# Hybrid conv and attention layer on 8 cores: the order of the first loads and who waits for which of them

**Profile.** One profiled execution on the slowest core, in us unless ns is written; L12 is line 12 of the kernel. 1 busy time (PEld: TensorE's weight loads), 2 busy tenths in 40 slices (PEclk: granted clock), 3 DMA queues, 4 the chain that ended last, 5 costly groups with the idle time before them and its releaser, 6 DMA issues.

```text
span 2388.9 us, 55275 instructions; the slowest of 8 cores (2366.1 to 2388.9 us)
## 1 busy us (share of the span) xinstructions
PE 2251.5 (94%) x19712; PEld 1064.0 (45%) x19712; DVE 1032.6 (43%) x1715; ACT 1677.0 (70%) x2001; POOL 579.3 (24%) x741
## 2 busy tenths in 40 slices
PE   5989899999999989999999999999999999999996
PEld 2444444444444434444444444444444444434342
DVE  3535554545445364334224424432442442553633
ACT  3258788878987778778788878878888887322311
POOL 1422323323233331241014013101401310321301
PEclk9999999999999989999999999999999999999998
DMA  9766868577577956776636554564555455363543
GB/s 220 206 157 166 213 157 217 138 192 198 145 201 170 209 142 163 200 157 196 210 106 176 180 169 127 169 205 121 159 177 168 131 174 177 113 216 120 169 140 107
DMA packets 174023, 403.95 MB, mean 169 GB/s; under 512 B 19936, under 2 KB 52192, under 8 KB 173632
## 3 DMA queue, kind: packets, MB, share of 16 engines
q1 hardware_dynamic: 127008, 274.64, 38.8%
q0 software_dynamic: 46752, 125.78, 22.0%
HBM read 364.47 MB, written 77.86 MB: 185 GB/s over the span
## 4 chain that ended last, share of the span: by engine, by line
PE 81%; DMA 5%; issue 5%; ACT 4%; DVE 3%; POOL 1%; SPq 1%; DVEq 0%; ACTq 0%; POOLq 0%
PE pbig L1207 81%; ACT s_pt L1379 2%; DMA s_xs<-xT 2%; DMA s_kv<-kv_s 1%; DMA s_u<-u_s 1%; ACT L1379 1%; DVE s_hT L1185 1%; DVE s_x L1185 1%; SPq L1966 1%; DMA s_wr<-wd_b 1%; DVE s_tmp L1184 0%; ACT s_rstd L1379 0%; DMA s_kq<-kq_s 0%; DMA s_xh<-xh 0%; DMA wd_b<-w_down 0%
## 5 line engine op out<-in xcount | busy, mean ns | idle before, releaser
L1379 ACT ACTIVATE s_pt<-pbig,s_tb 128x1024 bf16<-128x1024 f32 x1024 | 1084.9, 1111 | 201.5 <-PE pbig L1207 199.3
L1207 PE MATMUL pbig<-s_h,s_wr 128*128 128x512 bf16 x2816 | 674.9, 382 | 12.7 <-DVE s_sa L1185 7.6
L1207 PEld LDWEIGHTS pbig<-s_h,s_wr 128*128 128x128 bf16 x2816 | 251.9, 98 | 316.6 <-issue 69.8
L1207 PEld LDWEIGHTS pbig<-s_kv,s_pt 128*128 128x128 bf16 x8192 | 293.2, 98 | 138.5 <-issue 102.9
L1207 PE MATMUL pbig<-s_qr,s_kv 64*128 64x512 bf16 x2048 | 321.7, 386 | 33.8 <-ACT s_pt L1379 30.5
L1207 PE MATMUL pbig<-s_kv,s_pt 128*128 128x65 bf16 x8192 | 334.3, 195 | 0.5 <-DVE s_atok L1184 0.5
L1185 DVE SCALAR_TENSOR_TENSOR s_sa<-s_th,pbig 128x512 f32<-128x512 f32 x176 | 120.7, 686 | 375.3 <-ACT s_th L1379 375.1
L1184 POOL TENSOR_TENSOR s_ssA<-s_ssA,s_sqr 128x512 f32<-128x512 f32 x112 | 151.8, 1355 | 477.1 <-ACT s_sqr L1379 475.2
L1207 PE MATMUL pbig<-s_actA,s_wr 128*128 128x512 bf16 x1024 | 244.8, 380 | 4.6 <-DMA s_wr<-wd_b 4.6
L1379 ACT ACTIVATE s_th<-pbig 128x512 f32<-128x512 f32 (+1 forms) x212 | 126.0, 594 | 161.9 <-PE pbig L1207 159.1
L1207 PEld LDWEIGHTS pbig<-s_qr,s_kv 64*128 64x128 bf16 x2048 | 73.8, 94 | 260.8 <-issue 257.4
(11 more groups left out here) (146 smaller groups left out, 2297.4 us busy)
## 6 DMA issues: line engine op xcount, KB each, us to landing
s_kv<-kv_s SPq DMA_DIRECT2D x288, 258.0 KB, 3.9
s_wr<-wg_b SPq DMA_DIRECT2D x88, 512.0 KB, 4.4
s_wr<-wu_b SPq DMA_DIRECT2D x88, 512.0 KB, 5.3
s_wr<-wd_b SPq DMA_DIRECT2D x128, 352.0 KB, 3.5
s_xs<-xT POOLq DMA_DIRECT2D x44, 512.0 KB, 7.0
s_u<-u_s POOLq DMA_DIRECT2D x32, 540.0 KB, 12.4
s_x<-xT POOLq DMA_DIRECT2D x32, 512.0 KB, 8.4
yT<-s_x SPq DMA_DIRECT2D x28, 512.0 KB, 4.8
```

What stands on the lines that cost most here:

```text
L1207: ins = eng.matmul(out, lhsT=lhsT, rhs=rhs, start=start, stop=stop, **kw)
L1379: eng.activation(out=out, in_=in_, func=func, **kw).then_inc(sems[u.sem], 1)
```

**Timings so far.**

- median of three runs: 2383.61 us (2380.52 to 2385.87)
- the profiled execution: 2390.45 us
- span of its slowest core (core 1): 2388.9 us
- spans of all 8 cores: 2366.1 to 2388.9 us
- mean granted clock of the cores: 0.976 to 0.983
- TensorE matmul: 2251.5 us busy, 94% of the span
- ScalarE: 1677.0 us, 70%
- VectorE: 1032.6 us, 43%
- GpSimd: 579.3 us, 24%
- HBM read and written by the core: 364.47 MB and 77.86 MB

**Reference program.**

```python
h = rmsnorm(x, g_mix_pre)                        # x (4, 8192, 1024) float32
proj = h @ w_in                                  # columns [GLU value | GLU gate | q | k | v | f]
a_val, a_gate, q, k, v, f_logit = split(proj)
u = a_val * sigmoid(a_gate)
conv_out = silu(layernorm(causal_depthwise_conv(u, width 31)))
log_f = log_sigmoid(f_logit + b_forget)          # 8 heads of 64
attn = forgetting_attention(q, k, v, log_f)      # causal, logits plus the cumulated log_f
x = x + rmsnorm(concat(conv_out, attn) @ w_out)
h = rmsnorm(x)
x = x + rmsnorm((silu(h @ w_gate) * (h @ w_up)) @ w_down)   # D_FF 2816
```

**Change tried.** The pieces of chunk 1 wait until the first half of K's weights has landed (SyncE's row then holds back all behind them). K's weights are loaded as two halves of 256 columns with a semaphore each, and both wait for `x0` piece 5, that is for 6 of the 8 pieces of chunk 0. V's weights wait for the same piece. The K groups 0 and 1 wait for the first half, 2 and 3 for the second. The planner is told of all of it, of a wait of chunk 2's pieces behind chunk 1's too, and half the time for each half.

```diff
@@ def x_piece
-        P.dma(q, ("x", i, g), (q + ("_xsb" if i in X_OTHER else "_xs"), g), 262144, [("hs", b, 2 * g), ("hs", b, 2 * g + 1)])
+        P.dma(q, ("x", i, g), (q + ("_xsb" if i in X_OTHER else "_xs"), g), 262144, ([("wk", 0)] if i == 1 else [("x", 1, 3)] if i == 2 else []) + [("hs", b, 2 * g), ("hs", b, 2 * g + 1)])
@@ def p_stream
         P.dma("pool", ("wf",), "wf", 32768)
-        P.dma("pool", ("wk",), "wk", 1048576)
         for g in range(8):
             P.dma("sp", ("x0", g), ("xs0", g // 2), 131072, batch=2)
         P.dma("sp", ("vecs",), "small", 43008, batch=3)
+        for g in range(2):
+            P.dma("pool", ("wk", g), ("wk", g), 524288, [("x0", 5)], half=True)
         P.add("pool", ("ones",), 0.5)
-        P.dma("pool", ("wv",), "wv", 1048576, [("x0", 3)])
+        P.dma("pool", ("wv",), "wv", 1048576, [("x0", 5)])
@@ def p_kv
-            b = yield from group(("kp", i, hp), 8, lambda ks: [("wk",)] + [("hs", i, k) for k in ks])
+            b = yield from group(("kp", i, hp), 8, lambda ks: [("wk", hp // 2)] + [("hs", i, k) for k in ks])
@@ TensorE, kind "kp"
-                e.wait_ge(*on("wk"))
+                e.wait_ge(*on("wk", hp // 2))
@@ GpSimd
             elif kind == "wk":
-                eng.dma_start(out=winKV[:, :, 0:512], in_=win_d[:, :, C_K:C_V]).then_inc(s, 16)
+                g, = idx
+                e.wait_ge(*on("x0", 5))
+                eng.dma_start(out=winKV[:, :, 256 * g:256 * g + 256], in_=win_d[:, :, C_K + 256 * g:C_K + 256 * g + 256]).then_inc(s, 16)
             elif kind == "wv":
-                e.wait_ge(*on("x0", 3))
+                e.wait_ge(*on("x0", 5))
@@ SyncE, kind "x"
+                if i == 1:
+                    e.wait_ge(*on("wk", 0))
```

**Effect.** The edit hardly moved the run time (+0.37%).

The changed kernel takes **2393.03 us** (median of 7 runs, 2387.46 at the lowest) where the kernel before takes 2383.61: a ratio of **1.0037**, 95% interval 1.0023 to 1.0051, that is 5.5 to 12.2 us more. Measured once more beside two of the experiments it was 1.0033 (1.0004 to 1.0062). The forecast was 2392.0 us in a range from 2381.5 to 2397.5. The profiled execution takes 2395.75 us, its slowest core is core 3 with a span of 2394.2 us (2367.1 to 2394.2 over the cores). Ratios leave out executions that were disturbed, on either side; medians quoted by themselves do not.

What follows compares the result with a forecast made beforehand. It took TensorE's matmuls, 81% of the span, to bound the kernel. V's weights landing at 40.5 us gave T + 20.5 - 52.63 = +8.4 us at K of chunk 1; 2383.6 + 8.4 = 2392.0 us, range 2381.5 to 2397.5.

Steps and rivals of the forecast that it cites:

- T: Time when V's weights have landed at the start; forecast 40.5 us, between bounds of 37.8 and 44.2.
- T + 17.7: Start of K of chunk 1 on TensorE: 8.2 + 1.9 + 6.8 + 0.8 us behind the landing of V's weights.
- Both starts at the low clock: TensorE restarts slowly after idling, at V of chunk 0 and at K of chunk 1; 2.8 us each.
- I cost the splitting at nothing: Loading K's weights as halves was to keep 0.147 MB/us and cost nothing, at most 1.2 us.
- the 0.065 us a packet excludes that: Bound on K's split weights: 0.065 us a packet rules out 29 us, leaving at most 8.4 against 7.2 us.
- the 1.3 MB that were left: K's and V's weights still to load when chunk 1 starts flowing at 17.5 us; 20.3 us at 0.064 MB/us.
- For the slowest engine 2.7 of 6.4 us were taken: V's landing: the last DMA engine was 6.4 us behind before; T was taken near the middle of 37.8 and 44.2.
- +8.4 us: Delay of K of chunk 1, T + 20.5 - 52.63, carried to the kernel's end; +5.7 and +12.1 by T's bounds.
- I find nothing there that gives the time back: Behind K of chunk 1 order and waits stay the same, so the 8.4 us carry to the end.
- Early weights: Rival: V's weights land at about 31 to 32, K of chunk 1 comes 3.6 us earlier, faster; chance 0.10.
- No idling, T about 35 to 36, no measurable change: Rival: TensorE hardly idles ahead of V, the clock stays up, K of chunk 1 at 53.7, +1 us; chance 0.17.
- The break-even: V's weights landing at 32.1 us would leave K of chunk 1 neither earlier nor later than before.

Runs made afterwards that it cites:

- e3: The changed kernel with K's weights in one load again, chunk 1's pieces waiting for the whole of it; ratio 0.9997 to the kernel before.
- e15: The changed kernel measured once more without an edit; ratio 1.0033 to the kernel before.
- e12: Kernel before with K's weights behind piece 3 of chunk 0, chunk 2 behind V's weights, chunk 1's squares behind chunk 0's root; K of chunk 1 at 44.5, no ratio given.
- e16: e12 with one more wait: the GLU's weights are issued only when chunk 2 has landed; ratio 0.9996 to the kernel before.
- e11: Changed kernel with K's weights whole behind piece 3 of chunk 0, chunk 2 held until V's weights are in, convolution weights built later; ratio 0.9979 to the kernel before.
- e14: Kernel before with only K's weights, whole, put behind piece 3 of chunk 0; 10 us late at the convolution, no ratio given.

**Why the prediction was right, and where its steps were not.**

**The mechanism.** Right: V's weights became the wait ahead of V (6.20 us), and the order behind V decides what a given landing T is worth. T + 17.7 was predicted for K of chunk 1; on core 3 it is 57.09 - 39.2 = 17.9 behind the landing, 16.9 in the mean. Both starts at the low clock came: 8 matmuls in 3.57 and 16 in 6.16 us, with a granted clock of 0.54 in the 5 us around each, near the lower level of 1.2 GHz (columns as in the earlier trace rows):

```profile
38.00:43.00 5.00, 3.63 (x9) 1.31 (x10) 0.00 (x0) 1.01 (x2) 0.00 (x0) 0.54 1.07 226
...
55.00:60.00 5.00, 3.91 (x34) 1.91 (x35) 1.71 (x5) 2.38 (x7) 0.89 (x1) 0.54 0.87 230
```

**The step that failed: "I cost the splitting at nothing", with at most 1.2 us.** The halves went at 0.110 MB/us on core 3 and 0.102 in the mean, not at 0.147. With K's weights whole, in e3, V's weights land 4.2 us earlier, of which some 2.3 belong to the rate and 1.9 to chunk 1 being released later, by the estimate given there. The 0.147 MB/us of the earlier trace rows was taken from a stretch of mixed packets (0.76 MB in 1264, 0.6 KB each, 0.065 us a packet); here a packet took 115.2% x 16 x 5 / 1084 = 0.085 us. The bound "the 0.065 us a packet excludes that" took a duration of another stretch for a constant. The stretch of the earlier trace rows also was one in which the other cores loaded less: the same queue moved 0.06 to 0.61 MB on them in those 5 us, against 0.76; whether that is why its packets were faster is not shown. The Trainium skill, page "DMA: Bandwidth & Descriptors", section "Bandwidth", gives as its rule to batch DMAs to at least 1 MiB, which the prediction set aside. It points the right way: e3's whole load is the better one.

**Other terms were off, and two of them cancelled.** (1) Chunk 0 was to be in at 10.4; it was in at 13.5 on core 3 (its last squares run at 13.59), which is 2.1 MB in 11 us, 0.19 MB/us and not 0.27. K's weights were issued at 12.67, not 9.4, and chunk 1 at 21.6, not 16. K of chunk 0 began at 23.4 instead of 21. (2) Beside chunk 1 the weights were to get 0.064 MB/us. From 21.6 to 39.2 GpSimd's queue moved 1.62 MB, 0.092 MB/us (the last bit of it s_winQ), so the 1.3 MB that were left took about 14 us instead of 20.3:

```profile
q0 software_dynamic: 1993, 1.62, 64.5%
q1 hardware_dynamic: 909, 2.48, 45.2%
```

(3) For the slowest engine 2.7 of 6.4 us were taken. When V's weights were in, the queue had moved 2.28 MB since 10 us, 0.18 more than the two weights: 2 us at 0.092 MB/us, about what was taken. So T came to 39.2 against 40.5 because chunk 1 left 5.6 us later than forecast and the rest then went 6 us faster; that these two cancelled is luck.

**The size.** +8.4 us was forecast for K of chunk 1 with its low clock. With the measured T of 39.2 the same sum gives +7.1, and core 3 against core 1 shows 57.09 + 6.16 - 3.61 - 52.63 = +7.0. In the means over the cores it is +5.6 (second half of K of chunk 1), since core 3 stands 1.8 us behind its mean there and core 1 only 0.4. So part of the agreement of 8.4 with the time's 8.8 us is chance. The first convolution is 4.5 and 3.6 us later in the two profiles of the changed kernel, the end 8.8 and 7.9 us by the ratios. The interval of the second measurement (1 to 15 us) holds 4.5 us, that of the first (5.5 to 12.2) just does not. The two profiled executions differ by 5.3 us (2395.75 and 2390.45). And in the mean over the spans of all eight cores, where the slowest does not decide alone, e15 ends 6.1 us (standard error 1.3) behind the kernel before in the executions that its ratio uses, near the 5.1 of its K of chunk 1, and e3 2.4 us (0.9), near its 2.3. So the loss of the start is found again at the end; what the slowest core adds to it, some 2 us, stays open.

**"I find nothing there that gives the time back"** holds for a loss: K of chunks 2 and 3 are 5.6 and 4.9 us late. It does not hold for a gain, as e12 and e16 show: behind chunk 1 lie the loads of chunks 2 and 3 and the store of V, and in these two runs they did not come earlier with it.

**The rivals.** Early weights did not happen in the changed kernel, but e11 reaches T = 31.5 with the same order of sum, K and V. The rival had -3.6 us there; the second 16 matmuls of K of chunk 1 start 0.6 us earlier, the first convolution 2.7, and no gain in time is measurable. "No idling, T about 35 to 36, no measurable change" is e3: T = 34.6 and 0.9997. Its "the clock stays up" did not hold, as the first 16 matmuls of K of chunk 1 took 5.82 us on e3's core 0. The break-even is the part that held best. The rule T - 32.1 gives +2.5 for e3 and -0.6 for e11, where +2.3 and -0.6 were seen at the second 16 matmuls of K of chunk 1; for the changed kernel's mean it gives +6.7, and +5.6 was seen.

**What to carry to other kernels.**

When loads are the bound at the start, list for each stall what becomes late next, and price the two orders apart: the rows that a planner lays from new waits can cost more (10.3 us here, with the old loads) than the new loads give back (4.7). Before splitting a load, measure the rate of the very row length that results, under the traffic that it will have; and follow a gain to the first buffer that is freed by a store, since a queue that is full anyway takes an early start back.

**What the runs showed of the hardware.**

- Casting loads by GpSimd's queue, with SyncE's idle, means over the eight cores from 16 to 20 us: 0.102 MB/us in the changed kernel and 0.113 in e15 with 0.5 KB packets, 0.130 in e3 with 1 KB packets (all by what is written). In e12, a little later and with 0.42 MB of SyncE's beside it, the 1 KB packets reach 0.145.
- Beside SyncE's loads the same queue gets 0.064 MB/us before, 0.078 in e14 and 0.092 in the changed kernel, of 0.23 to 0.25 for both. The Trainium skill, page "DMA: Bandwidth & Descriptors", section "Queues, rings and completion order", says that each engine goes round its queues packet by packet. The profile's packets, which need not be the ones that the page means, do not come one for one: 918 of GpSimd's beside 554 of SyncE's in e14, 1993 beside 909 in the changed kernel.
- Casting loads that GpSimd issues into idle queues begin late: on core 3 of the changed kernel they were issued at 12.67, and 0.01 MB had moved by 16. In the mean over the cores the first packets come 2.2 us after the issue. In this gap the engines are idle if the other queue is held back.
- The same store of V took 10.2 us from issue to landing before (core 1) and 22.7 beside the GLU's weights (e16, core 2).
